# Feed-forward weights loaded during the last turns of the token-mixing loop

### Which function is being tuned?

```python
for layer in range(DEPTH):
    u = rms_norm(h, norm_mix_g[layer])
    proj = u @ w_in[layer] + b_in[layer]
    ...
    merged = (gates[..., :D_MODEL] * (y_attn @ w_br_attn[layer])
              + gates[..., D_MODEL:] * (y_rwkv @ w_br_rwkv[layer]))
    h = h + merged @ w_o[layer]
    f = rms_norm(h, norm_ffn_g[layer])
    h = h + (jax.nn.silu(f @ w_ffn_gate[layer]) * (f @ w_ffn_up[layer])) @ w_ffn_down[layer]
return rms_norm(h, norm_final_g)[:, N_META:]
```

### Which lines change?

Blocks of SBUF (`RA`, `U1` to `U5`) are now allocated outside both phases, and buffers of both phases are named inside them. In turn 31 of the first phase GpSimd loads the gate weights 0 to 4 and the up weights 0, in turn 32 the up weights 1 and 2; SyncE loads the feed-forward norm's scale row and the first tile of `h1scr` in turn 32; in turn 33 the first tile's feed-forward norm and transpose are done. Between the gate loads 0 to 4 GpSimd waits for each to land. The second phase loads what remains and starts its norm with tile 2. At the start, the first input tile is loaded ahead of the constants, and the gate, branch and output weights of the first phase are loaded at the ends of turns -2, -1 and 0, in place of all together.

```diff
+        RA = sb0("RA", [128, 20736], BF16)
+        U1, U2, U3 = [sb0("U%d" % k, [128, 2048]) for k in (1, 2, 3)]
+        U4 = sb0("U4", [128, 4096], BF16)
+        U5 = sb0("U5", [128, 2048], BF16)
+        f_wg = [v3(RA[:, 4096 * g:4096 * g + 4096], 512) for g in range(5)]
+        f_wu = [v3(u[:].bitcast(BF16), 512) for u in (U1, U2, U3)]
...
+            wqkv = RA[:, 0:6144].rearrange("p (c n) -> p c n", c=8)
+            wfm = RA[:, 6144:20736].rearrange("p (c n) -> p c n", c=8)
...
 def m_pool(pool):
...
-                t = pool.dma_start(out=wgate[:, :, 0:512], in_=w_gate.rearrange("(c p) n -> p c n", p=128)[:, :, 0:512])
-                t.then_inc(s_M_init_wgate0, 16)
...
                 for i in range(-2, 34):
+                    n = i + 0
+                    if n >= 31 and n <= 31:
+
+                        t = pool.dma_start(out=f_wg[0][:], in_=w_fg.rearrange("(c p) n -> p c n", p=128)[:, :, 0:512])
+                        t.then_inc(s_ffa_wg0[n % 1], 16)
+
+                        pool.wait_ge(s_ffa_wg0[(n) % 1], dma_at(n, 31, 1))
+                        t = pool.dma_start(out=f_wg[1][:], in_=w_fg.rearrange("(c p) n -> p c n", p=128)[:, :, 512:1024])
+                        t.then_inc(s_ffa_wg1[n % 1], 16)
...
+                        pool.wait_ge(s_ffa_wg3[(n) % 1], dma_at(n, 31, 1))
+                        t = pool.dma_start(out=f_wg[4][:], in_=w_fg.rearrange("(c p) n -> p c n", p=128)[:, :, 2048:2560])
+                        t.then_inc(s_ffa_wg4[n % 1], 16)
+
+                        t = pool.dma_start(out=f_wu[0][:], in_=w_fu.rearrange("(c p) n -> p c n", p=128)[:, :, 0:512])
+                        t.then_inc(s_ffa_wu0[n % 1], 16)
+                    n = i + 0
+                    if n >= 32 and n <= 32:
+
+                        t = pool.dma_start(out=f_wu[1][:], in_=w_fu.rearrange("(c p) n -> p c n", p=128)[:, :, 512:1024])
+                        t.then_inc(s_ffb_wu1[n % 1], 16)
+
+                        t = pool.dma_start(out=f_wu[2][:], in_=w_fu.rearrange("(c p) n -> p c n", p=128)[:, :, 1024:1536])
+                        t.then_inc(s_ffb_wu2[n % 1], 16)
+                    n = i + 0
+                    if n >= 33:
+
+                        pool.wait_ge(s_ffc_dve, at(FFC_DVE, n, 33, "meansq"))
+                        t = pool.tensor_tensor(out=st4[:, 2:3], in0=st4[:, 1:2], in1=rm05[:, 0:1], op=ALU.pow)
+                        t.then_inc(s_ffc_pool, 1)
...
+                    n = i + 2
+                    if n <= 0:
+
+                        t = pool.dma_start(out=wgate[:, :, 0:512], in_=w_gate.rearrange("(c p) n -> p c n", p=128)[:, :, 0:512])
+                        t.then_inc(s_late0_wgate0[n % 1], 16)
...
 def m_sp(sp):
...
+                n = 0
+                t = sp.dma_start(out=xb[:], in_=xe[n * 128:(n + 1) * 128, :])
+                t.then_inc(s_head_x[n % 2], 16)
...
+                    n = i + 0
+                    if n >= 32 and n <= 32:
+
+                        sp.wait_ge(s_pre_pe, at(PRE_PE, n, 0, "P5"))
+                        sp.wait_ge(s_atm_yT[(n) % 2], dma_at(n, 1))
+                        t = sp.dma_start(out=f_grow[:], in_=gffnd.broadcast_to([128, D]))
+                        t.then_inc(s_ffb_grow[n % 1], 16)
+
+                        t = sp.dma_start(out=f_h1[:], in_=h1scr[0:128, :])
+                        t.then_inc(s_ffb_h[n % 1], 16)
...
 def f_pool(pool):
...
-                t = pool.dma_start(out=wg[:, :, 0:512], in_=w_fg.rearrange("(c p) n -> p c n", p=128)[:, :, 0:512])
-                t.then_inc(s_F_init_wg0, 16)
...
+                t = pool.dma_start(out=f_wu[3][:], in_=w_fu.rearrange("(c p) n -> p c n", p=128)[:, :, 1536:2048])
                 t.then_inc(s_F_init_wu3, 16)
```

More of the change, by code:

```diff
@@ L107 @@
 HEAD0_POOL = order_of("pad0", "pad1", "pad2", "pad3", "padz")
+FFC_ACT = order_of("square")
+FFC_DVE = order_of("meansq", "scale")
+FFC_POOL = order_of("rstd")
 DOWN_PE = order_of("d0", "d1")
@@ L150, in sem, with sb0 @@
             return es0.enter_context(nc.semaphore(name))
+        def sb0(name, shape, dt=F32):
+            return es0.enter_context(nc.sbuf_tensor(name, list(shape), dt))
+        RA = sb0("RA", [128, 20736], BF16)
[4 more added lines that the diff above has]
+        f_wu = [v3(u[:].bitcast(BF16), 512) for u in (U1, U2, U3)]
+        f_h1 = U4[:, 0:2048].bitcast(F32)
+        f_fT = v3(U4[:, 2048:3072], 128)
+        f_xsb = U4[:, 3072:4096]
+        f_grow = U5[:].bitcast(F32)
         with ExitStack() as es:
@@ L157, in ps @@
                 return es.enter_context(nc.psum_tensor("m_ps%d" % i, [128, 512], F32))
+            wqkv = RA[:, 0:6144].rearrange("p (c n) -> p c n", c=8)
+            wfm = RA[:, 6144:20736].rearrange("p (c n) -> p c n", c=8)
+            xb, grow = U1[:, 0:1024], U1[:, 1024:2048]
+            pf = U2[:, 0:1536].rearrange("p (c t) -> p c t", c=12)
+            xsb = U2[:, 1536:2048].bitcast(BF16)
+            KK, Mm, TA = [v3(U3[:, 512 * k:512 * k + 512], 128) for k in range(3)]
+            w2a2 = U3[:, 1536:2048]
+            PT, Pb = v3(U4[:, 0:1152], 128), U4[:, 1152:2304]
+            qT, BT = [v3(U4[:, k:k + 512], 128) for k in (2304, 2816)]
+            lora = v3(U4[:, 3328:4096].bitcast(F32), 128)
+            Ast, Nst = [v4(U5[:, k:k + 512]) for k in (0, 512)]
+            KT, yat = v3(U5[:, 1024:1536], 128), v3(U5[:, 1536:2048])
             uT = [sb("uT%d" % i, [128, 8, 128], BF16) for i in range(4)]
-            qT = sb("qT", [128, 4, 128], BF16)
             Kbuf = sb("Kbuf", [128, 272], BF16)
-            Pb = sb("Pb", [128, 1152], BF16)
-            PT = sb("PT", [128, 9, 128], BF16)
-            yat = sb("yat", [128, 8, 64], BF16)
             yTa = [sb("yTa%d" % i, [128, 4, 128], BF16) for i in range(2)]
@@ L199, in build_program @@
             yTr = [sb("yTr%d" % i, [128, 4, 128], BF16) for i in range(2)]
-            KK, Mm, TA, Wb, Yf, Ysq = [sb(m, [128, 4, 128]) for m in ("KK", "Mm", "TA", "Wb", "Yf", "Ysq")]
+            Wb, Yf, Ysq = [sb(m, [128, 4, 128]) for m in ("Wb", "Yf", "Ysq")]
             vb = KK[:].rearrange("p c t -> p (c t)").bitcast(BF16)[:, 0:512].rearrange("p (c t) -> p c t", c=4)
@@ L207, in build_program @@
             arT = sb("arT", [128, 4, 2, 2, 64], BF16)
[L208 removed]
             NB, NK = [sb(m, [128, 2, 4, 2, 64], BF16) for m in ("NB", "NK")]
[L210 removed]
+            TT, Vst = [sb(m, [128, 2, 4, 64], BF16) for m in ("TT", "Vst")]
             BKst = sb("BKst", [128, 2, 2, 4, 64], BF16)
@@ L255, in build_program @@
             s_M_init_wfm3 = sem("M_init_wfm3")
[L256 to L262, removed]
             s_M_init_zeros = sem("M_init_zeros")
             s_M_init_omm = sem("M_init_omm")
+            s_late0_wgate0 = [sem("late0_wgate0_%d" % k) for k in range(1)]
+            s_late0_wgate2 = [sem("late0_wgate2_%d" % k) for k in range(1)]
+            s_late0_wba = [sem("late0_wba_%d" % k) for k in range(1)]
+            s_late1_wgate1 = [sem("late1_wgate1_%d" % k) for k in range(1)]
+            s_late1_wbr = [sem("late1_wbr_%d" % k) for k in range(1)]
+            s_late1_wgate3 = [sem("late1_wgate3_%d" % k) for k in range(1)]
+            s_late2_wo = [sem("late2_wo_%d" % k) for k in range(1)]
             s_merge_x = [sem("merge_x_%d" % k) for k in range(2)]
@@ L274, in build_program @@
             s_head_cs = [sem("head_cs_%d" % k) for k in range(2)]
+            s_ffa_wg0 = [sem("ffa_wg0_%d" % k) for k in range(1)]
+            s_ffa_wg1 = [sem("ffa_wg1_%d" % k) for k in range(1)]
+            s_ffa_wg2 = [sem("ffa_wg2_%d" % k) for k in range(1)]
+            s_ffa_wg3 = [sem("ffa_wg3_%d" % k) for k in range(1)]
+            s_ffa_wg4 = [sem("ffa_wg4_%d" % k) for k in range(1)]
+            s_ffa_wu0 = [sem("ffa_wu0_%d" % k) for k in range(1)]
+            s_ffb_wu1 = [sem("ffb_wu1_%d" % k) for k in range(1)]
+            s_ffb_wu2 = [sem("ffb_wu2_%d" % k) for k in range(1)]
+            s_ffb_grow = [sem("ffb_grow_%d" % k) for k in range(1)]
+            s_ffb_h = [sem("ffb_h_%d" % k) for k in range(1)]
+            s_ffc_fT = [sem("ffc_fT_%d" % k) for k in range(1)]
             def m_pe(pe):
@@ L839, in m_pe @@
                         t.then_inc(s_pre_pe, 1)
+                pe.wait_ge(s_late0_wgate0[0], dma_at(0, 0, 1))
+                pe.wait_ge(s_late0_wgate2[0], dma_at(0, 0, 1))
+                pe.wait_ge(s_late0_wba[0], dma_at(0, 0, 1))
+                pe.wait_ge(s_late1_wgate1[0], dma_at(1, 1, 1))
+                pe.wait_ge(s_late1_wbr[0], dma_at(1, 1, 1))
+                pe.wait_ge(s_late1_wgate3[0], dma_at(1, 1, 1))
+                pe.wait_ge(s_late2_wo[0], dma_at(2, 2, 1))
                 pe.wait_ge(s_seq_pe, at(SEQ_PE, 32, 0, "ds1"))
@@ L887, in m_pe @@
                 pe.wait_ge(s_head0_pool, at(HEAD0_POOL, 0, 0, "padz"))
+                pe.wait_ge(s_ffa_wg0[0], dma_at(31, 31, 1))
+                pe.wait_ge(s_ffa_wg1[0], dma_at(31, 31, 1))
+                pe.wait_ge(s_ffa_wg2[0], dma_at(31, 31, 1))
```

(177 more changed lines are left out.)

236 lines of the change are left out of this document (105 added, 131 removed).

### Where does the old version spend its time?

How to read it: one execution, slowest core, us unless ns; L and a number is a source line. 1 busy time by engine, 2 the same in 40 slices (tenths; PEclk the granted TensorE clock), 3 DMA queues, 4 the chain that set the end, 5 groups by cost and what they waited for, 6 DMA issues and landing times.

```text
span 2739.6 us, 100414 instructions; the slowest of 8 cores (2721.9 to 2739.6 us)
## 1 busy us (share of the span) xinstructions
PE 2472.7 (90%) x41981; PEld 2036.7 (74%) x41981; DVE 1507.1 (55%) x3321; ACT 1130.3 (41%) x3023; POOL 804.9 (29%) x1229
## 2 busy tenths in 40 slices
PE   2689999999999999999999995459999999999998
PEld 1467787877878787787778774447887888888876
DVE  2556777676777767777676762123443443343433
ACT  1356565665656566665656651011121121111111
POOL 3324445444544545444444443000000000000000
PEclk9679999999999999999999998579999999999999
DMA  9712122222212222222222223951111111111110
GB/s 167 110 40 58 47 65 60 65 57 53 72 47 67 58 65 61 57 64 51 62 58 65 57 49 75 170 107 44 56 41 43 56 44 40 56 44 42 54 44 25
DMA packets 241246, 170.88 MB, mean 62 GB/s; under 512 B 192672, under 2 KB 214304, under 8 KB 240800
## 3 DMA queue, kind: packets, MB, share of 16 engines
q1 hardware_dynamic: 213728, 133.03, 19.4%
q0 software_dynamic: 27072, 31.43, 7.9%
HBM read 116.91 MB, written 33.55 MB: 55 GB/s over the span
## 4 chain that ended last, share of the span: by engine, by line
PE 80%; DMA 6%; POOL 4%; issue 4%; ACT 2%; another core or an unknown queue 2%; DVE 1%; SPq 1%; POOLq 0%; ACTq 0%; DVEq 0%
PE f_ps L2232 6%; PE f_ps L2236 6%; PE m_ps L779 2%; PE m_ps L599 2%; PE m_ps L722 2%; PE m_ps L439 2%; PE f_ps L2283 2%; PE f_ps L2307 2%; PE f_ps L2275 2%; PE f_ps L2299 2%; PE f_ps L2291 2%; PE m_ps L539 2%; PE m_ps L695 2%; PE m_ps L571 2%; PE m_ps L447 2%
## 5 line engine op out<-in xcount | busy, mean ns | idle before, releaser
L2232 PE MATMUL f_ps<-f_wd,f_aT 128*128 128x512 bf16 x704 | 159.5, 383 | 29.9 <-DMA f_wd<-w_fd 29.1
L2368 ACT ACTIVATE f_ob<-f_h 128x1024 f32<-128x1024 f32 x32 | 33.9, 1058 | 344.6 <-DVE f_h L2443 344.6
L2570 POOL TENSOR_TENSOR f_st<-f_st,f_rm 128x1 f32<-128x1 f32 x32 | 17.7, 554 | 524.3 <-DVE f_st L2422 524.3
L2236 PE MATMUL f_ps<-f_wd,f_aT 128*128 128x512 bf16 x704 | 157.2, 379 | 0.0
L2576 POOL TENSOR_TENSOR f_st4b<-f_st4b,f_rm 128x1 f32<-128x1 f32 x32 | 17.5, 548 | 464.5 <-DVE f_st4b L2456 464.5
L2232 PEld LDWEIGHTS f_ps<-f_wd,f_aT 128*128 128x128 bf16 x704 | 67.9, 98 | 107.6 <-issue 33.5
L2236 PEld LDWEIGHTS f_ps<-f_wd,f_aT 128*128 128x128 bf16 x704 | 68.8, 98 | 83.2
L599 PE MATMUL m_ps<-m_wqkv,m_uT 128*128 128x512 bf16 x264 | 69.2, 409 | 42.4 <-DMA m_uT<-m_xsb 42.4
L2221 PE MATMUL f_ps<-f_fT,f_wg 128*128 128x128 bf16 x1024 | 64.0, 222 | 37.8 <-DMA f_fT<-f_xsb 37.8
L2440 DVE TENSOR_TENSOR f_h<-f_ps,f_h 128x512 f32<-128x512 f32 x32 | 22.1, 691 | 131.7 <-PE f_ps L2232 131.7
L2443 DVE TENSOR_TENSOR f_h<-f_ps,f_h 128x512 f32<-128x512 f32 x32 | 22.2, 692 | 129.8 <-PE f_ps L2236 129.8
(11 more groups left out here) (482 smaller groups left out, 8054.7 us busy)
## 6 DMA issues: line engine op xcount, KB each, us to landing
m_xb<-xe SPq DMA_DIRECT2D x33, 512.0 KB, 4.3
m_xr<-xe SPq DMA_DIRECT2D x32, 512.0 KB, 3.7
h1scr<-m_xr SPq DMA_DIRECT2D x32, 512.0 KB, 3.0
f_h<-h1scr SPq DMA_DIRECT2D x32, 512.0 KB, 4.3
out<-f_ob SPq DMA_DIRECT2D x32, 512.0 KB, 2.9
f_wd<-w_fd POOLq DMA_DIRECT2D x2, 2816.0 KB, 100.5
f_wg<-w_fg POOLq DMA_DIRECT2D x5, 1024.0 KB, 41.9
f_wu<-w_fu POOLq DMA_DIRECT2D x5, 1024.0 KB, 48.4
```

The costliest lines, as they stand in the source:

```text
L2232: t = pe.matmul(D0[:], aT[n % 2][:, fc, :], wd[:, fc, 0:512], start=(fc == 0), stop=(fc == NFC - 1))
L2236: t = pe.matmul(D1[:], aT[n % 2][:, fc, :], wd[:, fc, 512:1024], start=(fc == 0), stop=(fc == NFC - 1))
```

### How fast was the old version?

| what | value |
|---|---|
| timed, median of 3 runs | 2914.97 us (2746.31 to 3078.29) |
| profiled execution, its own time | 2740.87 us |
| its span on the slowest core | 2739.6 us |
| TensorE matmul busy | 2472.7 us (90%) |
| VectorE busy | 1507.1 us (55%) |
| ScalarE busy | 1130.3 us (41%) |
| GpSimd busy | 804.9 us (29%) |
| chain that ended last: PE / DMA | 80% / 6% |

### What was predicted before the run?

The prediction took the kernel to be bound by weight loads around the change. It summed 55 + 4 - 35 - 13 = 11 us gained from the profiled 2740.9 us, giving 2730 us, range 2690 to 2765 us.

### Did it help?

New time over old: 1.0045, so close to no change.

The changed kernel is slower: its ratio to the kernel before is 1.0045, with a 95% interval from 1.0028 to 1.0063, which is about 12 us of 2746. The median of 22 runs is 2759.69 us against 2746.01 us. In some executions the cores of one die, four of the eight, run slower, whatever the kernel; the ratios leave such executions out and the medians do not, so the ratios are what is read here.

A forecast was written before the change was run, and what follows sets the result against it.

The forecast's parts named there:

- 55 us gained at the end of the loop: After the token-mixing loop: 8.4 MB of feed-forward weights loaded in turns 31 and 32 save about 55 us before the down projection.
- 35 us lost in turn 31: Turn 31: GpSimd waits for four loads, 8 to 9 us each; nearly all of about 35 us falls on the path.
- 13 us for what follows there: Turn 31: 13 us allowed for transposes beside two loads in flight and TensorE running slower after its stall.
- holding them back gives perhaps 4 us: Start: loads queued behind the last input weight take some bandwidth; holding them back gains perhaps 4 us.
- feared other side: Turn 31 stall costs 45 us and transposes of the last three turns another 40 us; slower, at about 2767 us.

### Why was the prediction right or wrong?

The forecast was 2730 us, 11 us faster, as a sum of four terms: 55 us gained at the end of the loop, 35 us lost in turn 31 while GpSimd waits for its loads and 13 us for what follows there, and 4 us gained at the start. The kernel came out 0.45% slower (interval 0.28 to 0.63), about 12 us. The first three terms held. The one of the start had the wrong sign, and it decides the outcome.

**The main cause of the slowdown is the new start.** First-phase weights that were queued all at once at the beginning are issued in portions at the ends of turns -2, -1 and 0. The kernel before with only the new start (the portions, and the first input tile loaded first) took 1.0076 of its time (1.0054 to 1.0098), about 21 us more; the changed kernel with only the portions undone took 0.998 (0.9962 to 0.9998). Three loads of 1024 KB fly through the beginning of turn 0, one of 2048 KB through that of turn 1. The transposes of the queries, which attention waits for, took 12.3 and 11.3 us there, where the one of turn 0 took 2.4 us before; turn 0 became 12.8 us longer and turn 1 10.1 us. Of these 22.9 us some 3.7 us are GpSimd's issuing of the loads, which stands in the chain as well.

**The step that failed: "holding them back gives perhaps 4 us".** The forecast counted what the start loses in competition and not where the held-back loads go. Its first half was right: the last input weight landed 47.2 us after its issue in place of 49.5, and the matmuls that close the first head began 2.3 us earlier than before, and 3.3 us earlier than in the changed kernel with the portions undone. The second half, the cost of the loads where they land, was put at nothing; it was about 23 us. Turn -1, in which these loads flew before, has no attention and so no transpose of queries to delay, while turns 0 and 1 have. That the place decides, and not the issuing by itself, was shown by a kernel that issued the same seven loads inside the loop, all at the end of turn -2: it began turn 2 at 203.1 us (before 203.0, changed 224.6). The forecast had used a slow transpose beside loads, 14.0 us, for turn 31; the same number in turns 0 and 1, in place of 2.4 us, would have given an estimate of 23 us.

**The end of the loop: forecast 55 us gained, measured 54.1.** The second phase waits for the weights that are still to be loaded, and half of them were already there: from the last store to the first down projection 71.2 us in place of 125.2.

**Turn 31: forecast 35 us for the stall and 13 us for what follows, measured 48.4 us together.** GpSimd was held for 37.3 us by four loads of 8.3 to 9.0 us, and TensorE waited 38.4 us for the first result behind it. Then a transpose of 9.88 us beside two loads made it wait another 5.9 us, and it was busy for 43.0 us in the turn in place of 38.7, at a mean granted clock of 0.67 in place of 0.89. The 13 us were allowed for slow transposes and a slower TensorE together; that the total fits to half a microsecond is partly luck. With the four waits taken out the kernel took 0.9954 (0.9936 to 0.9972) of the time before, about 25 us less than with them. While GpSimd waited, TensorE stood idle and its granted clock fell to 0.50, its lower level of 1.2 GHz. Waiting between the loads cost more than transposes that run beside all six.

**The feared other side** was that stall and transposes at the end would eat the gain, at 2767 us. The kernel did end slower, at 2759.69 us, but by the start; without the portions the rest of the change is a gain of about 5 us. That 2759.69 us lies inside the stated range, 2690 to 2765 us, is luck: the range had no loss at the start in it.

The sum that the traces give on core 4 is 54.1 - 48.4 - 3.3 - 20.8 = -18.4 us, where 3.3 us are turns 32 and 33, with two more loads in flight, a term that the forecast left out. What stays open is why the portions cost 18 us by one comparison and 21 by the other, which the two intervals allow, and why the cores differ (turn 2 is 12 to 26 us late). A kernel without the portions and without the waits was not run; the two ratios taken together let one expect about 30 us less than before, an estimate.

### What carries over to other kernels?

A load that is moved out of one place is moved into another: price it where it lands, by the small transfers on the critical path of that stretch, and put it where these are fewest: with all seven loads in turn -1 that turn got 4.6 us longer, with the portions turns 0 and 1 got 22.9 us longer. An engine that waits for its own load also holds all its other work; issuing the loads in a row and letting the transposes share the DMA engines was 25 us cheaper here than waiting between them. When a term of a forecast is a small gain from less competition, look for the same bytes further on before adding it.

### What did the runs show of the hardware?

A transpose through DMA that landed in 2.3 to 3.2 us in turn 0 of the kernel before, and in up to 4.5 us in turn 2 of the changed kernel, where no weight load is in flight either, took 6.8 to 18.6 us beside one to seven weight loads. It did not wait for loads that were issued ahead of it: with six in flight the queries landed after 10.8 us, while the loads went on for more than 20 us.

One load of 1024 KB at a time did not fill the DMA engines. In the stretch from 1640 to 1660 us of the changed kernel, in most of which one load of turn 31 is in flight at a time, the engines moved 105 GB/s at a busy share of 0.71; in the next phase, with the loads queued, 180 GB/s at 1.28 (the share adds up the time of all packets, so it can exceed 1). Core 4: us, PE, PEld, DVE, ACT and POOL busy with counts, granted clock, DMA share, GB/s:

```profile
1640.00:1660.00 20.00, 0.00 (x0) 0.00 (x0) 0.00 (x0) 0.00 (x0) 3.31 (x5) 0.50 0.71 105
...
1780.00:1800.00 20.00, 12.09 (x208) 11.66 (x208) 7.08 (x11) 3.81 (x7) 0.00 (x0) 0.95 1.28 180
```
